# Five gate tile pairs as seven products of summed half blocks instead of eight

## What was changed

For j = 3 to 7 the pair `ga`, `gb` is seen as a 2 x 2 matrix of blocks (A11 and A12 are the halves of `ga` over features 0 to 511 and 512 to 1023, A21 and A22 those of `gb`), and the activations as 2 x 2 blocks of 512 features by 256 tokens. The four result blocks are made from seven block products (Strassen's scheme in Winograd's form) of 4 feature blocks x 3 passes x 256 columns. GpSimd makes the four weight sums S1 to S4 of each pair. The four token sums T1 to T4 are made once, from tokens loaded again, in the last plain gate tiles: ScalarE scales them by the gain, VectorE subtracts, and both split them; T1 and T2 are kept where the halo of `h` was, T4 over the second half of tokens of `h`'s first features. Partial results are copied out of PSUM by ScalarE and added by VectorE. The weight slots are used in halves of 512 columns, and the branch tile becomes two such operands a and b. The residual loads start two gate columns later.

```diff
+FOLD = 3
+NF = KD - FOLD
+OPERANDS = ("A11", "S1", "A12", "S2", "a", "S4", "S3", "b", "A22")
+NO = len(OPERANDS)
+QT = T // 2
...
+def operand_slot(n):
+    return (2 * (PLAIN % SPLITS) + n) % (2 * SPLITS)
...
-RESIDUAL_AT = [INDEX[("ga", 2)] + 2 * m for m in range(NB)]
+TOKENS_AT = [INDEX[("ga", 2)] + i for i in range(4)]
+RESIDUAL_AT = [INDEX[("ga", 4)] + 2 * m for m in range(NB)]
...
+        xs = arena_f[:, 2 * D:6 * D].rearrange("p (k t) -> p k t", k=KD)
+        t1, t3 = xs[:, 0:4, 0:QT], xs[:, 0:4, QT:T]
+        t4, t2 = xs[:, 4:8, 0:QT], xs[:, 4:8, QT:T]
...
+        s1, s3, s2, s4 = [u_flat[:, i * T:(i + 1) * T] for i in range(4)]
...
+        def operand_source(j, kind):
+            if kind[0] == "S":
+                return {"S1": s1, "S2": s2, "S3": s3, "S4": s4}[kind]
+            tile = {"A11": "ga", "A12": "ga", "A22": "gb", "a": "ab", "b": "ab"}[kind]
+            half = kind in ("A12", "A22", "b")
+            return raw[:, INDEX[(tile, j)] % RAWS, half * T:(half + 1) * T]
...
+        def t_parts(i):
+            if i == 1:
+                return (quarters(t1), halos(h_hi[:, 0:4, :]), halos(h_lo[:, 0:4, :]))
+            if i == 2:
+                return (quarters(t2), halos(h_hi[:, 4:8, :]), halos(h_lo[:, 4:8, :]))
+            return (t4, h_hi[:, 0:4, P + QT:P + T], h_lo[:, 0:4, P + QT:P + T])
...
+            def weight_sums(j):
+                for kind in ("ga", "gb"):
+                    w = INDEX[(kind, j)]
+                    pool.wait_ge(raw_in[w % RAWS], raw_count(w))
+                a11, a12 = operand_source(j, "A11"), operand_source(j, "A12")
+                a22 = operand_source(j, "A22")
+                a21 = raw[:, INDEX[("gb", j)] % RAWS, 0:T]
+                done = 4 * (j - FOLD)
+                if j > FOLD:
+                    pool.wait_ge(op_lo, operand_number(j - 1, "S3") + 1)
+                nc.gpsimd.tensor_tensor(s1, a21, a22, ALU.add).then_inc(sum_made, 1)
+                nc.gpsimd.tensor_tensor(s3, a11, a21, ALU.subtract).then_inc(sum_made, 1)
+                pool.wait_ge(sum_made, done + 1)
+                nc.gpsimd.tensor_tensor(s2, s1, a11, ALU.subtract).then_inc(sum_made, 1)
+                pool.wait_ge(sum_made, done + 3)
+                nc.gpsimd.tensor_tensor(s4, a12, s2, ALU.subtract).then_inc(sum_made, 1)
...
+            def operand_hi(j, kind):
+                n = operand_number(j, kind)
+                if kind[0] == "S":
+                    act.wait_ge(sum_made, 4 * (j - FOLD) + {"S1": 1, "S3": 2, "S2": 3, "S4": 4}[kind])
+                else:
+                    w = INDEX[({"A": "ga", "a": "ab", "b": "ab"}[kind[0]] if kind != "A22" else "gb", j)]
+                    act.wait_ge(raw_in[w % RAWS], raw_count(w))
+                if n < 2 * SPLITS:
+                    act.wait_ge(tile_done, PLAIN - SPLITS + 1 + n // 2)
+                else:
+                    act.wait_ge(op_used, n - 2 * SPLITS + 1)
+                nc.scalar.activation(operand(n)[0], operand_source(j, kind), ACT.Copy).then_inc(op_hi, 1)
...
+            def copy_product(j, a, half):
+                at = NO * (j - FOLD)
+                src, used = {(0, 0): (x_bank(j), 1), (1, 1): (z_bank, 2), (0, 1): (x_bank(j), 4)}[(a, half)]
+                act.wait_ge(op_used, at + used)
+                act.wait_ge(merged_l, j - 1)
+                nc.scalar.activation(gate[:, j % 2, a, half * QT:(half + 1) * QT], src[:, 0:QT],
+                                     ACT.Copy).then_inc(copied, 1)
...
+            def folded_step(j):
+                if j == FOLD:
+                    operand_hi(j, "S3")
+                operand_hi(j, "b")
+                copy_product(j, 0, 0)
+                operand_hi(j, "A22")
+                if j > FOLD:
+                    folded_tanh(j - 1, 0)
+                    folded_tanh(j - 1, 1)
+                if j == KD - 1:
+                    copy_product(j, 1, 1)
+                    merge_hi(j - 1)
+                    copy_product(j, 0, 1)
+                    split(INDEX[("out", 0)])
+                    split(INDEX[("out", 1)])
+                    folded_tanh(j, 0)
+                    split(INDEX[("out", 2)])
+                    folded_tanh(j, 1)
+                    split(INDEX[("out", 3)])
+                    merge_hi(j)
+                    return
+                operand_hi(j + 1, "A11")
+                copy_product(j, 1, 1)
+                operand_hi(j + 1, "S1")
+                merge_hi(j - 1)
+                copy_product(j, 0, 1)
+                operand_hi(j + 1, "A12")
+                operand_hi(j + 1, "S2")
+                operand_hi(j + 1, "a")
+                operand_hi(j + 1, "S4")
+                operand_hi(j + 1, "S3")
...
-            for t in GATE_TILES[2:]:
+            for t in GATE_TILES[2:GATE_TILES.index(("gb", FOLD - 2))]:
                 finish([t], True)
-            for i in range(len(OUT_TILES) - AHEAD):
-                split(INDEX[("out", i)] + AHEAD)
+            finish([("gb", FOLD - 2)], True)
+            for k in range(KD):
+                scale_tokens(k)
+            finish([("ab", FOLD - 2)], True)
+            t_hi(1)
+            operand_hi(FOLD, "A11")
+            operand_hi(FOLD, "S1")
+            gate_tanh(("ga", FOLD - 1))
+            t_hi(3)
+            t_hi(2)
+            operand_hi(FOLD, "A12")
+            operand_hi(FOLD, "S2")
+            gate_tanh(("gb", FOLD - 1))
+            t_hi(4)
+            operand_hi(FOLD, "a")
+            operand_hi(FOLD, "S4")
+            for j in range(FOLD, KD):
+                folded_step(j)
+            for i in range(SPLITS, len(OUT_TILES)):
+                split(INDEX[("out", i)])
...
+            def operand_lo(j, kind):
+                n = operand_number(j, kind)
+                dve.wait_ge(op_hi, n + 1)
+                hi, lo = operand(n)
+                nc.vector.tensor_tensor(lo, operand_source(j, kind), hi.bitcast(F32),
+                                        ALU.subtract).then_inc(op_lo, 1)
...
+            def t_make(i):
+                if i == 1:
+                    dve.wait_ge(tokens_done, KD)
+                    nc.vector.tensor_tensor(t1, t3, t1, ALU.subtract).then_inc(t_made, 1)
+                if i == 3:
+                    nc.vector.tensor_tensor(t3, t2, t3, ALU.subtract).then_inc(t_made, 1)
+                if i == 2:
+                    dve.wait_ge(t_made, 1)
+                    nc.vector.tensor_tensor(t2, t2, t1, ALU.subtract).then_inc(t_made, 1)
+                if i == 4:
+                    dve.wait_ge(t_made, 3)
+                    nc.vector.tensor_tensor(t4, t4, t2, ALU.subtract).then_inc(t_made, 1)
...
+            def folded_output(j, which):
+                n, read = NO * (j - FOLD), 4 * (j - FOLD)
+                first, second = slice(0, QT), slice(QT, T)
+                ga, gb = gate[:, j % 2, 0, :], gate[:, j % 2, 1, :]
+                rstd = rstd_row[:, OWN]
+                if which == "ga first":
+                    dve.wait_ge(op_used, n + 3)
+                    dve.wait_ge(copied, 3 * (j - FOLD) + 1)
+                    nc.vector.tensor_tensor(ga[:, first], ga[:, first], y_bank[:, 0:QT],
+                                            ALU.add).then_inc(win_read, 1)
+                if which == "ga second":
+                    dve.wait_ge(op_used, n + 6)
+                    dve.wait_ge(copied, 3 * (j - FOLD) + 3)
+                    nc.vector.tensor_tensor(ga[:, second], ga[:, second], z_bank[:, 0:QT],
+                                            ALU.add).then_inc(win_read, 1)
+                    dve.wait_ge(win_read, read + 2)
+                    nc.vector.tensor_tensor(ga, ga, rstd, ALU.mult).then_inc(gate_full, 1)
+                if which == "gb second":
+                    dve.wait_ge(op_used, n + 7)
+                    dve.wait_ge(copied, 3 * (j - FOLD) + 2)
+                    nc.vector.tensor_tensor(gb[:, second], gb[:, second], x_bank(j)[:, 0:QT],
+                                            ALU.add).then_inc(win_read, 1)
+                    dve.wait_ge(win_read, read + 3)
+                    nc.vector.tensor_tensor(gb[:, second], gb[:, second], rstd[:, second],
+                                            ALU.mult).then_inc(gate_full, 1)
+                if which == "gb first":
+                    dve.wait_ge(op_used, n + 9)
+                    nc.vector.tensor_tensor(gb[:, first], x_bank(j)[:, 0:QT], rstd[:, first],
+                                            ALU.mult).then_inc(win_read, 1)
...
+            def folded_step(j):
+                if j > FOLD:
+                    folded_output(j - 1, "gb first")
+                else:
+                    operand_lo(j, "S3")
+                operand_lo(j, "b")
+                operand_lo(j, "A22")
+                merge_f(j - 1)
+                folded_output(j, "ga first")
+                if j == KD - 1:
+                    merge_lo(j - 1)
+                    split(INDEX[("out", 0)])
```

(240 more changed lines are left out.)

16 lines of the change are left out of this document (11 added, 5 removed).

## The computation

```python
def reference(x, norm_g, w_in, attn_sink, pool_w, pool_scale, w_branch_a, w_branch_b, w_out, final_norm_g):
    ...
        h = rms_norm(x, norm_g[l])
        proj = jnp.einsum('bsd,de->bse', h, w_in[l])
        q, k, v, z_a, u_b, z_b, g_a, g_b = jnp.split(proj, offsets, axis=-1)
        attn = windowed_gqa(q, k, v, attn_sink[l]) * jax.nn.silu(z_a)
        y_a = jnp.einsum('bsc,cd->bsd', attn, w_branch_a[l])
        pool = multiscale_pool(u_b, pool_w[l], pool_scale[l]) * jax.nn.silu(z_b)
        y_b = jnp.einsum('bsc,cd->bsd', pool, w_branch_b[l])
        merged = jax.nn.sigmoid(g_a) * y_a + jax.nn.sigmoid(g_b) * y_b
        x = x + jnp.einsum('bsd,de->bse', merged, w_out[l])
    return rms_norm(x, final_norm_g)
```

## Where the time went without the edit

| | before |
|---|---|
| median of 3 runs | 343.65 us (343.62 to 344.25) |
| profiled execution, its own time | 343.74 us |
| its span, slowest core | 341.6 us |
| TensorE busy | 331.5 us, 97%, 1606 matmuls |
| VectorE busy | 207.1 us, 61% |
| ScalarE busy | 163.0 us, 48% |
| GpSimd busy | 46.6 us, 14% |

### Its profile

One profiled execution on the slowest core, in us unless ns is written; L12 is line 12 of the kernel. 1 busy time (PEld: TensorE's weight loads), 2 busy tenths in 40 slices (PEclk: granted clock), 3 DMA queues, 4 the chain that ended last, 5 costly groups with the idle time before them and its releaser, 6 DMA issues.

```text
span 341.6 us, 4244 instructions; the slowest of 8 cores (339.3 to 341.6 us)
## 1 busy us (share of the span) xinstructions
PE 331.5 (97%) x1606; PEld 275.6 (81%) x1606; DVE 207.1 (61%) x352; ACT 163.0 (48%) x297; POOL 46.6 (14%) x46
## 2 busy tenths in 40 slices
PE   5999999999999999999999999999999999999992
PEld 2888878889898988988788888888888888887882
DVE  1798289667898989996845535262626262713445
ACT  4796296335877978875713232322323131312222
POOL 2003100000206247263600000000000000000010
PEclk9899999999999999999999999999999999999998
DMA  7975124130110032213069632423231313200113
GB/s 160 318 239 149 61 65 145 47 123 9 61 63 8 4 123 63 69 61 125 0 183 317 211 123 72 135 70 122 64 123 61 125 61 124 96 28 0 53 72 123
DMA packets 12116, 34.66 MB, mean 101 GB/s; under 512 B 1600, under 2 KB 3264, under 8 KB 12096
## 3 DMA queue, kind: packets, MB, share of 16 engines
q1 hardware_dynamic: 11808, 34.19, 30.8%
q10 hardware_dynamic: 288, 0.20, 0.2%
HBM read 32.29 MB, written 2.10 MB: 101 GB/s over the span
## 4 chain that ended last, share of the span: by engine, by line
PE 92%; issue 3%; DMA 2%; DVE 1%; ACT 1%; POOLq 0%; POOL 0%; SPq 0%; ACTq 0%
PE bank L1121 25%; PE bank L1123 25%; PE bank L1122 25%; PE bank L1154 4%; PE bank L1243 3%; PE bank L1156 2%; PE bank L1228 2%; DMA arena_f<-in_x_t 2%; PE bank L1230 2%; PE bank L1256 2%; PE bank L1255 2%; DVE w_lo L754 0%; ACT w_hi L504 0%; ACT h_hi L509 0%; DVE arena_f L1004 0%
## 5 line engine op out<-in xcount | busy, mean ns | idle before, releaser
L1121 PE MATMUL bank<-h_hi,w_hi 128*128 128x512 f32 (+1 forms) x288 | 107.8, 374 | 0.1
L1123 PE MATMUL bank<-h_hi,w_lo 128*128 128x512 f32 (+1 forms) x288 | 106.7, 371 | 0.0
L1122 PE MATMUL bank<-h_lo,w_hi 128*128 128x512 f32 (+1 forms) x288 | 106.7, 371 | 0.0
L754 DVE TENSOR_TENSOR w_lo<-raw,w_hi 128x1024 fp32r<-128x1024 f32 (+1 forms) x51 | 62.5, 1233 | 20.8 <-ACT w_hi L504 20.8
L1121 PEld LDWEIGHTS bank<-h_hi,w_hi 128*128 128x128 f32 x288 | 54.3, 189 | 9.9 <-DVE w_lo L754 0.8
L1123 PEld LDWEIGHTS bank<-h_hi,w_lo 128*128 128x128 f32 x288 | 54.3, 189 | 9.8
L1122 PEld LDWEIGHTS bank<-h_lo,w_hi 128*128 128x128 f32 x288 | 54.3, 189 | 9.0
L504 ACT ACTIVATE w_hi<-raw 128x1024 fp32r<-128x1024 f32 (+1 forms) x51 | 50.1, 989 | 19.0 <-PE bank L1123 15.6
L867 DVE TENSOR_TENSOR arena_f<-bank,rstd_row 128x512 f32<-128x512 f32 x26 | 17.8, 686 | 31.4 <-PE bank L1123 31.4
L620 ACT ACTIVATE arena_f<-arena_f 128x512 f32<-128x512 f32 x16 | 10.1, 631 | 45.9 <-DVE arena_f L867 45.9
L984 DVE SCALAR_TENSOR_TENSOR arena_f<-arena_f,bank 128x512 f32<-128x512 f32 x16 | 10.3, 684 | 30.0 <-PE bank L1123 30.0
(11 more groups left out here) (139 smaller groups left out, 506.7 us busy)
## 6 DMA issues: line engine op xcount, KB each, us to landing
raw<-in_w_in SPq DMA_DIRECT2D x31, 512.0 KB, 3.7
raw<-in_w_ab SPq DMA_DIRECT2D x8, 512.0 KB, 3.5
raw<-in_w_out SPq DMA_DIRECT2D x8, 512.0 KB, 3.3
arena_f<-in_x_t SPq DMA_DIRECT2D x8, 384.0 KB, 9.1
arena_f<-in_x SPq DMA_DIRECT2D x4, 512.0 KB, 8.1
out<-arena_f SPq DMA_DIRECT2D x6, 256.0 KB, 2.1
raw<-in_w_in SPq DMA_DIRECT2D x8, 128.0 KB, 8.1
raw<-in_w_in SPq DMA_DIRECT2D x2, 256.0 KB, 9.1
```

What stands on the lines that cost most here:

```text
L754: nc.vector.tensor_tensor(w_lo[:, w % SPLITS, 0:n], raw[:, w % RAWS, 0:n], w_hi[:, w % SPLITS, 0:n].bitcast(F32), ALU.subtract).then_inc(s ...
L1121: nc.tensor.matmul(dst, a[0], b[0], start=start, stop=False)
L1122: nc.tensor.matmul(dst, a[0], b[1], start=False, stop=False)
L1123: return nc.tensor.matmul(dst, a[1], b[0], start=False, stop=stop)
```

## Timing with the edit

The kernel now needs 0.89% more time.

The changed kernel is slower: ratio 1.0089 to the kernel before, 95% interval 1.0069 to 1.0109, where 338.1 us was forecast.

The account below looks back on a forecast made before the run. TensorE's matmul time was taken as the bound: a gate pair falls from 11.1 to 9.9 us, saving 1.2, five pairs 6.0, less 0.5 for hand-overs and split moving operands; 343.65 - 5.5 = 338.1 us, range 337.3 to 340.2.

Parts of the forecast that it names:

- TensorE bounds the stage, and a step lasts about 15.5 us: Folded gate pairs: TensorE's matmuls set the time, 9.9 us per pair plus 5.6 for the branch tile, about 15.5 us.
- Operands run almost a step ahead, and the tightest hand-over has 2 us to spare: Folded steps: eight half slots let operands run almost a step ahead; second half of second gate has some 2 us spare.
- The first step has 5 to 8 us of token sums on each engine, in a stretch where both were half idle: First folded step, behind the token sums: 5 to 8 us of them on each engine, both half idle there before.
- strongest counter-case: GpSimd's sums slow VectorE by a third, 12 us become 16; steps grow to about 17 us, kernel 345.2; slower 0.04.

## Looking back

### Why the prediction was wrong

The main cause: in the first folded step TensorE stood without work, and that ate more than the shorter matmul stream gave. Two things did it, and taking each away gave time back. First, a wait in the load queue and the residual loads behind it held back the weights of the next pair: with both moved three tiles later, the kernel took 341.7 us (ratio to the kernel before 0.9928 instead of 1.0089, some 5.5 us). Second, GpSimd's weight sums slow VectorE where it has no slack: with the sums of the first folded pair left out as well, the kernel took 337.3 us (ratio 0.9813, some 4 us more). With the loads moved, all sums left out and GpSimd made to do four subtractions per pair that nobody reads, it took 343.1 us, so what costs is that VectorE gets slower, not that the sums come late. Nothing else is missing from the folded stretch: its five pairs then take 77.4 us without a wait. Of the kernels run, the fastest that still makes every sum took 341.7 us.

- *TensorE bounds the stage, and a step lasts about 15.5 us.* Right. The later steps measured 15.54 us at full clock against 16.7, and with both causes away the whole came to 337.3 us, 0.8 us below the forecast of 338.1. That kernel leaves one of five sets of sums out, so it shows the pace and not a time that the change could keep.
- *Operands run almost a step ahead, and the tightest hand-over has 2 us to spare.* This step failed. It counted engines and slots and not the order of the queue that loads the weights. A residual load, which must wait for the end of the token sums, stood there ahead of the weights of `ga` 4 and `gb` 4 (the gate tiles of the second folded pair): on core 3 it waited 23.4 us, they were issued at 211.8 us and the GpSimd sum that needed the second began at 220.6. The prediction also took ScalarE's queue as if a late operand of the next step could hold only the next step. The high part of that operand stood ahead of the copy of a partial product of the running step and waited 5.65 us for its weight, the next one 2.85 us for a sum, and TensorE waited 2.4 and 1.8 us for the copies behind them. With the wait put back ahead of `ga` 4 and only the residual loads kept later, the ratio was 0.9993: late issue and shared DMA engines both count, roughly 2.2 and 3.3 us.
- *The first step has 5 to 8 us of token sums on each engine, in a stretch where both were half idle.* This step failed too, for VectorE. Its four token subtractions take 4.9 us (1.22 each) and their low parts 5.0 (three at 1.21, two at 0.68), and the first pair's operands come on top. With the loads out of the way it was busy 15.0 of 15.74 us before the first folded step and 15.69 of 15.76 in it (core 1). A steady step leaves it at least 2.6 us (12.7 to 12.9 of 15.54 busy), and the prediction took the first step to have room as well.
- *GpSimd's sums slow VectorE only in the strongest counter-case, where every step becomes 17 us and the kernel 345.2.* The mechanism was real, its place and size were wrong. In a steady step the sums took VectorE from 10.95 to 12.9 us, not by a third to 16, and nobody waited. Only the first two sets met a VectorE with no slack, in the token sums and in the first folded step, and leaving the first set out gave back some 4 us, all that leaving out every set gives. A kernel without the second set alone was not run, so whether that would do as well is open. That 345.2 lies near the measured time is no merit of the counter-case: it charged the steady steps, which were free.
- *The granted clock was left out of the sum.* In the changed kernel core 3 waited 4.6 us in the folded stretch, which lasted 85.2 us instead of 77.4: most of the other 3.2 us is work done at the lower clock. TensorE was busy 1.59 of the 4 us from 216, and from 220 to 224 its granted clock was 0.50 (1.2 GHz), from 224 to 228 0.69. The page "TensorE: Matmul & The Clock Gate" of the Trainium skill (section "What's actually happening") has the engine fall to the 1.2 GHz state when idle; core 3 agrees. But not every such wait brings it: core 0 of the same execution waited 2.3 and 1.9 us and kept a granted clock of 1.00, and with the loads moved a wait of 1.8 us was followed by 0.67 over 3.5 us on core 1 and by 1.00 on cores 5 and 7. What parts these cores, the runs don't show. As the slowest of eight cores sets the time, one on which the clock falls is enough.

### What to carry to other kernels

Walk through every in-order queue, the load queue too, at the seam where a new scheme starts, and ask for each entry that waits what stands behind it and who needs that next; a wait that is harmless for its own load can hold the weights of the next stage. Take slack from the first step after the seam and not from the steady state: VectorE had 2.6 us free in a steady step and, with the loads moved, under 0.1 in the first. Before giving work to GpSimd, look at what VectorE does at that very time, and at how full it is there.

### What the runs showed of the hardware that was not expected

GpSimd's float32 additions and subtractions and VectorE's with two SBUF inputs nearly exclude each other; VectorE's operations with one input in PSUM are not slowed. With only the residual loads and their wait moved later, core 1, VectorE's timeline beside GpSimd's (second fence), whose sums ran from 211.3 to 218.1 us:

```profile
211.04 1.28 DVE L987 TENSOR_TENSOR w_lo<-raw,w_hi 128x512 fp32r<-128x512 f32 x2
212.25 1.27 DVE L1311 SCALAR_TENSOR_TENSOR arena_f<-arena_f,bank 128x512 f32<-128x512 f32 x2
213.55 1.73 DVE L1314 TENSOR_TENSOR arena_f<-arena_f 128x512 f32<-128x512 f32 x1
...
216.90 1.78 DVE L987 TENSOR_TENSOR w_lo<-u,w_hi 128x512 fp32r<-128x512 f32 x1
218.61 0.68 DVE L1319 TENSOR_TENSOR arena_r<-arena_f,arena_r 128x512 fp32r<-128x512 f32 x1
```

```profile
211.29 2.19 POOL L598 TENSOR_TENSOR u<-raw 128x512 f32<-128x512 f32 x1 [15.81 <-DVE w_lo L987]
213.45 1.29 POOL L599 TENSOR_TENSOR u<-raw 128x512 f32<-128x512 f32 x1
214.70 1.74 POOL L601 TENSOR_TENSOR u<-u,raw 128x512 f32<-128x512 f32 x1
216.51 1.62 POOL L603 TENSOR_TENSOR u<-raw,u 128x512 f32<-128x512 f32 x1
```

A VectorE operation of 0.68 us alone takes 1.73 and 1.78 us when a sum is already running, as if it waited for that one to end (a sum alone takes 1.27 us, as at 220.61 us in the changed kernel, core 3, with VectorE idle). It goes the other way too: the two low parts at 211.04 had the lead and kept 0.64 us each, and the sum that started beside them took 2.19. The two that read a PSUM bank (L1311) also take their usual 0.64 each. The page "SBUF — State Buffer" of the Trainium skill, section "SBUF: two separate sides", says that a VectorE operation with two SBUF inputs and a GpSimd operation that reads SBUF contend for a shared port pair, held by one of them for a whole instruction. The trace agrees in which operations suffer and in the size, up to 1.1 us for each one hit.

What a set of four sums costs VectorE depends on what the sums meet. A steady step has 1.9 us more of VectorE's time with them than without (12.89 against 10.95), the first folded step 2.7 (15.30 against 12.62). For the first set, with only the loads moved, the time from the merge at the head of the row (L1311) to the second token subtraction (L996) was 6.8 us on core 0 and 8.8 on core 2, against 5.6 on core 2 without sums: 1.2 and 3.2 us, by how the two engines' operations fell on each other.
